# A 16-byte touch of each row of the first weight slot, ahead of everything on ScalarE's DMA queue

**Profiler page.** One profiled execution on the slowest core, in us unless ns is written; L12 is line 12 of the kernel. 1 busy time (PEld: TensorE's weight loads), 2 busy tenths in 40 slices (PEclk: granted clock), 3 DMA queues, 4 the chain that ended last, 5 costly groups with the idle time before them and its releaser, 6 DMA issues.

```text
span 725.6 us, 6480 instructions; the slowest of 8 cores (724.5 to 725.6 us)
## 1 busy us (share of the span) xinstructions
PE 716.1 (99%) x2335; PEld 376.5 (52%) x2335; DVE 441.0 (61%) x1084; ACT 149.9 (21%) x247; POOL 18.2 (3%) x23
## 2 busy tenths in 40 slices
PE   7999999999999999999999999999999999999997
PEld 5987674456664444444444544544444444444443
DVE  1999893889411359999965665667999970000002
ACT  2223545563010221101222422422000000000001
POOL 1130020000000000000000000000000000000000
PEclk9999999999999999999999999999999999999999
DMA  8998999103079999999997887888999999999960
GB/s 233 332 327 267 329 336 344 64 1 115 1 233 334 331 335 302 283 302 305 311 295 262 272 280 255 277 273 265 311 305 303 308 309 306 305 299 313 305 215 29
DMA packets 28863, 191.77 MB, mean 264 GB/s; under 512 B 3472, under 2 KB 3744, under 8 KB 7072
## 3 DMA queue, kind: packets, MB, share of 16 engines
q1 hardware_dynamic: 28544, 191.10, 81.5%
q10 hardware_dynamic: 288, 0.27, 0.1%
HBM read 190.83 MB, written 0.52 MB: 264 GB/s over the span
## 4 chain that ended last, share of the span: by engine, by line
PE 97%; DMA 2%; DVE 0%; SPq 0%; issue 0%; ACT 0%
PE ps L451 44%; PE ps L737 29%; PE ps L511 5%; PE ps L493 4%; PE ps L600 4%; PE ps L581 4%; PE ps L726 2%; DMA ring<-wfront 2%; PE ps L595 1%; PE ps L747 1%; PE ps L462 1%; PE ps L547 0%; PE ps L531 0%; PE ps L687 0%; PE ps L645 0%; PE ps L502 0%
## 5 line engine op out<-in xcount | busy, mean ns | idle before, releaser
L451 PE MATMUL ps<-ring,xnT 128*128 128x512 f32 x576 | 251.5, 594 | 0.0
L737 PE MATMUL ps<-ring,later_turned 128*128 128x512 f32 x464 | 199.3, 592 | 0.0
L451 PEld LDWEIGHTS ps<-ring,xnT 128*128 128x128 f32 x576 | 107.9, 190 | 128.2 <-issue 128.1
L737 PEld LDWEIGHTS ps<-ring,later_turned 128*128 128x128 f32 x464 | 88.2, 190 | 111.0 <-issue 110.5
L1313 DVE STREAM_TRANSPOSE later_turned<-hid 32x256 f32<-32x256 f32 x240 | 104.5, 436 | 3.2
L1358 DVE TENSOR_TENSOR h_own<-ps,h_own 128x512 f32<-128x512 f32 x1 | 0.7, 691 | 119.4 <-PE ps L737 119.4
L1041 DVE SCALAR_TENSOR_TENSOR conv<-u,vec,conv 128x128 f32<-128x128 f32 x240 | 69.1, 364 | 0.0
L911 ACT ACTIVATE hid<-ps,stat 128x512 f32<-128x512 f32 x32 | 22.0, 688 | 179.4 <-PE ps L451 179.4
L1298 DVE TENSOR_TENSOR same<-iota,selT 128x512 f16<-128x512 f16 x32 | 22.0, 688 | 47.2 <-PE ps L726 42.3
L1139 DVE STREAM_TRANSPOSE probsT<-probs 32x512 f32<-32x512 f32 x64 | 45.0, 702 | 2.8 <-ACT probs L842 1.2
L930 ACT ACTIVATE y_sq<-h_own 128x512 f32<-128x512 f32 (+1 forms) x2 | 1.2, 576 | 216.5 <-DVE h_own L1364 216.5
(11 more groups left out here) (203 smaller groups left out, 510.8 us busy)
## 6 DMA issues: line engine op xcount, KB each, us to landing
ring<-utab SPq DMA_DIRECT2D x64, 1024.0 KB, 6.8
ring<-vtab SPq DMA_DIRECT2D x64, 1024.0 KB, 7.0
ring<-wfront SPq DMA_DIRECT2D x35, 1024.0 KB, 14.9
xall<-xall SPq DMA_DIRECT2D x8, 512.0 KB, 27.8
xtok<-xtok SPq DMA_DIRECT2D x8, 512.0 KB, 16.0
wkv<-wkv SPq DMA_DIRECT2D x1, 1280.0 KB, 23.8
ring<-wfront SPq DMA_DIRECT2D x2, 512.0 KB, 8.8
wq<-wq SPq DMA_DIRECT2D x1, 1024.0 KB, 29.0
```

What stands on the lines that cost most here:

```text
L451: last = mm(ps[:, bank, :], lhs[:, c, :], w[:, k, :], start=c == 0, stop=c == KC - 1)
L737: last = mm(ps[:, 6 + k, :], turned_panel(i)[:, n, :], rows[:, k * HALF:(k + 1) * HALF], start=a == 0, stop=a == TILES - 5)
```

**Old kernel.**

- median of 3 executions: 727.64 us (727.36 to 727.76)
- the profiled execution's own time: 727.49 us
- its span, slowest core (core 3): 725.6 us (all cores 724.5 to 725.6)
- TensorE busy: 716.1 us (99%)
- VectorE, ScalarE, GpSimd busy: 441.0, 149.9, 18.2 us
- chain of waits that ended last: PE 97%; DMA 2%
- HBM: 264 GB/s over the span
- granted TensorE clock: 0.998 to 1.000 on every core

**Task.**

```python
def hybrid_layer(x, norm_mix_g, w_in, ...):
    n = rms_norm(x, norm_mix_g)
    z = n @ w_in
    glu_a, glu_b, q_c, c_kv, k_rope, gate_c, gate_m = jnp.split(z, IN_SPLITS, axis=-1)
    y_conv = conformer_conv_branch(glu_a, glu_b, ...)   # u = a * sigmoid(b), causal conv, norm, silu, @ w_pw
    y_mla = mla_branch(q_c, c_kv, k_rope, ...)
    merged = sigmoid(gate_c + b_gate[0]) * y_conv + sigmoid(gate_m + b_gate[1]) * y_mla
    h = x + merged @ w_out
    return h + peer_ffn(rms_norm(h, norm_ffn_g), peer_w_q, peer_sub_keys, peer_u, peer_v)
```

**Change tried.** ScalarE's first instruction is now a DMA of 128 rows of 16 bytes from the first four columns of slot 0's source into a tile of its own, `early`, which nobody computes with. The gain's transfer follows it on the same queue. SyncE waits for it at the end, ahead of its store.

```diff
@@ -271,6 +271,7 @@
     junk = at("junk", [P, HALF], 217)
+    early = at("early", [P, 4], 187)
     turn = at("turn", [P, 2, HEADS * RH], 217)
@@ -285,7 +286,7 @@
-        gain_mix_in=1, vec_in=1, ...
+        early_in=1, gain_mix_in=1, vec_in=1, ...
@@ -426,6 +427,7 @@
         for s in range(S_OUT, SLOTS):
             slot(s)
+        sp.wait_ge(S["early_in"], 16)
         sp.wait_ge(S["final_ready"][1], 1)
         load(out[:, HALF:D], y_out[:, HALF:D], S["y_out"][1])
@@ -757,6 +759,7 @@
             fn(ap, ap, ACT.Sqrt).then_inc(S[out_sem], 1)
 
+        sc.dma_start(early[:], d["wfront"][0, :, 0:4]).then_inc(S["early_in"], 16)
         sc.dma_start(vec[:, 0:KC], d["vecs"][:, 0:KC]).then_inc(S["gain_mix_in"], 16)
         for n in range(2):
             sc.wait_ge(S["xown_in"][n], 16)
```

More of the change, by code:

```diff
@@ L286, in build @@
     names = dict(
-        gain_mix_in=1, vec_in=1, xown_in=2, first_in=1, junk_ready=1, tabs_in=1, slot_in=RING, wq_in=1, wkv_in=1, xall_in=KT, xtok_in=KT, rope_in=1, mask_in=1,
+        early_in=1, gain_mix_in=1, vec_in=1, xown_in=2, first_in=1, junk_ready=1, tabs_in=1, slot_in=RING, wq_in=1, wkv_in=1, xall_in=KT, xtok_in=KT, rope_in=1, mask_in=1,
         wqn_in=1, wqr_in=1, wkT_in=1, wv_in=1, bias_in=1, x_in=1, keys_in=1, gain_in=1, y_out=2,
```

**Predicted.** The prediction took TensorE, busy 99% of the span, to bound the kernel, with the weights bounding it before 14.96 us. Its sum was 727.64 - 0.8 = 726.8 us, range 725.4 to 728.0 us.

**After the run.** Slower: a run takes 3.8% more time than it did.

| | kernel before | changed kernel |
|---|---|---|
| median of seven executions each (the first three of the kernel before are those of the page before) | 727.59 us (727.16 to 727.94, 7) | 755.30 us (754.81 to 860.78, 7) |
| ratio | | 1.0378, 95% interval 1.0361 to 1.0395 |
| profiled execution | 727.49 us, span 725.6 us | 754.81 us, span 753.1 us |

In each of the seven timed executions of the changed kernel at least one pair of neighbouring cores had a mean granted TensorE clock of about 0.96, 16 of the 28 pairs in all (in one execution all four pairs, two of them at 0.84). No execution of the kernel before was longer than 727.94 us. Ratios here leave out executions in which one die ran longer than the other at a lower clock; the two that were left of the changed kernel (754.98 and 755.30 us) had a slow pair on each die.

The account below looks back on a forecast made before the run.

Parts of the forecast that it names:

- TensorE bounds the kernel, and the first weights bound TensorE until slot 1: Whole span: TensorE busy 99%; before 14.96 us it waits 1.18, 0.67 and 0.44 us for wfront transfers.
- The first half of slot 0 is slow because of first reads of the weights, and a touch takes 0.8 us of that out: Kernel start: a cost of first wfront reads, paid once; reading earlier beside xown saves a guessed 0.8 us, at most 2.29 us.
- The 25 GB/s that the prediction started from: First half of slot 0: engines move 25 GB/s while it is the transfer in turn, against 445 GB/s at 10 us.
- The gain moves by one issue, 0.40 us, and stays 3.5 us off the path: ScalarE's queue: one more issue of about 0.40 us delays the gain; xgain is ready 3.5 us before TensorE uses it.
- That this costs nothing: Kernel start: the gain's delay lies off the path, so no cost is set against the 0.8 us in the sum.
- the slack that was counted: Ahead of slot 0: xgain ready at 5.50 us, 3.5 us before TensorE uses it.
- The strongest way to the slower side, one issue passed on whole, 728.0 us: Kernel start: cold reads hold up engines carrying xown and the gain, plus 128 small packets; 0.4 us delay gives 728.0 us.

**Why the prediction was wrong.**

The change put a transfer of 16 bytes of every row of the first weight slot (the touch of slot 0) ahead of the transfer of the first norm's gain on ScalarE's DMA queue. The forecast was 726.8 us. A pair is two neighbouring cores (0 and 1, 2 and 3, and so on); it has fallen when its mean granted clock is under 0.99.

**The main cause of the 755.3 us** is a lower granted clock of TensorE on one to four pairs of cores, about 160 us long and 28 us dear where it was looked at. In the profile of the changed kernel cores 2 and 3 went from 1.00 to 0.81 at 14 us and back at 174 us, their larger matmuls in between took 16 to 18% longer (502 against 432 ns), and they ended at 753.1 us where the other six ended at 724.9 to 726.5 us. Up to the fall, TensorE had run filler matmuls, stood idle for 1.35 and 1.65 us on the two cores, and then run slot 0 without a pause. 0.81 of 2.4 GHz is about 1.94 GHz, between the two levels of 1.2 and 2.4 GHz. **The step of the prediction that failed** is that it had no term for the clock: it took the granted clock of 0.998 to 1.000 in the one profile before as given, and a fallen pair costs 28 us, 35 times its one gain of 0.8 us.

**The changed instructions were not shown to cause it.** Timed twice more, on two chips, beside the kernel before, the changed kernel had such a pair in 12 of 25 executions (14 of 100 pairs), and the kernel before in 32 of 70 over all the comparisons (49 of 280 pairs). The executions in which every core kept its clock had medians of 727.13 and 726.75 us with the change, and 727.17 and 726.83 us without; both ratios were 1.0000 (0.9989 to 1.0012 and 0.9986 to 1.0013). So with the clock kept the change is worth nothing within about 0.1%. The ratio of 1.0378 is one of executions in which pairs had fallen on both dies alike.

**What stays open**: why all seven executions behind the result had a fallen pair and the seven of the kernel before none. At a rate of 12 in 25, seven in a row come by chance about 6 times in 1,000 (0.48 to the seventh power). Pair by pair it is rarer still: 16 of 28 pairs had fallen, where 14 of 100 did later. At that rate, and at the 49 in 280 of the kernel before too, 16 or more come less than once in 100,000 tries if pairs fall independently. So chance at the later rates doesn't explain the first seven; something was different then. Whether it was the chip (which one they ran on isn't known) or the time alone, or the changed start under that condition, no run shows: the changed kernel was not timed again under it. Only the later comparisons say that the change is harmless.

Point by point:

- *TensorE bounds the kernel, and the first weights bound TensorE until slot 1.* Right for the kernel before. With the change the late gain took the weights' place: in the second chip's profile, in which every core kept its clock, seven of eight cores began slot 0 on it, and one wait for weights came after that (0.17 us). Slot 1 began there at 13.68 to 14.27 us, in the kernel before at 13.84 to 14.96 us, and the spans were 724.5 to 725.0 against 724.5 to 725.6 us. In the like profile of the first chip slot 1 began at 13.67 to 14.91 us.
- *The first half of slot 0 is slow because of first reads of the weights, and a touch takes 0.8 us of that out.* The gain of 0.8 us was wrong, and it was the only term of the sum; it was a guess. With the touch the transfers of core 2 still ran at 21, 66 and 128 GB/s from 4 to 7 us, against 37, 111 and 102 before and 463 at 10 us. The 25 GB/s that the prediction started from is the slowest window only; from 5 to 9 us the windows of that core have 90 to 182 GB/s. The time saved was 0.0 us (ratio 1.0000). What makes this stretch slow is still not known; a touch of 16 bytes of the same rows does not help it, and on core 3 it came 0.8 us ahead (its first packet started at 2.31 us, that of slot 0 at 3.15 us).
- *The gain moves by one issue, 0.40 us, and stays 3.5 us off the path.* Wrong by a factor of twelve. The issue moved by 0.44 us, the landing by 4.8 us on core 3 (VectorE started at 9.35 instead of 4.56 us), so the gain came onto the path and TensorE waited for it up to 1.96 us. With the touch reading another tensor the gain landed at 8.7 to 9.3 us all the same, and with the gain first and the touch second it was the touch that took 7.8 to 8.8 us to land; so it is the place on the queue and not what is read. In the kernel before, the gain's 128 small packets ran beside the first half of `xown` (the core's own tokens, the first transfer of SyncE's queue) and ended with it: on core 3 they started between 2.36 and 3.77 us. As second on its queue they ran beside the next transfer of the other queue, the slow first half of slot 0: they started between 3.69 and 8.50 us, and that half's 128 packets between 3.15 and 8.07 us. The Trainium skill, page "DMA: Bandwidth & Descriptors", section "Queues, rings and completion order", says that a DMA engine takes turns between its queues packet by packet. The packets of this trace agree: 98 of that half's 128 packets started in the same stretch as the gain's.
- *That this costs nothing.* It came out so, but by luck and not by the slack that was counted, which was used up. TensorE started up to 1.1 us later (core 5, 9.88 against 8.76 us), and then mostly found the second half of slot 0 and slot 1 already there, so its pauses (0.67 and 0.44 us on core 3 before) shrank or vanished. The late start took the place of waits that TensorE had anyway.
- *The strongest way to the slower side, one issue passed on whole, 728.0 us.* It missed what happened, as the lost time was not in the transfers. The profile of before had a granted clock of 0.998 to 1.000 on every core, and from that the clock was taken as given. Of 47 later executions of that kernel on one chip 20 had a fallen pair, and none of this was in the three executions and one profile that the prediction could see. The range of 725.4 to 728.0 us held the time of the changed kernel with its clock kept (727.13 and 726.75 us), and not the 755.3 us.

Two explanations of the fall did not hold: that it comes of running on without a pause once the late gain is there, and that it comes of the longer idle time ahead of slot 0. A pause of 0.69 to 1.58 us put back into slot 0 left fallen pairs in 5 of 10 executions. Four more filler matmuls, which closed the idle gap ahead of slot 0, left them in 5 of 6. With the gain on time there were some in 5 of 12 and in 1 of 12, and in one of those the clock fell just before 10 us, at the first matmuls of slot 0. What makes a pair fall stays open.

**What to carry to other kernels.**

An all-core kernel near 99% TensorE needs the granted clock of every core and every execution looked at before a difference is put down to an edit: here 28 us belonged to a clock that fell on pairs of cores, and it fell in the kernel before as well (32 of 70 executions). A comparison of one die with the other doesn't find it where both have a fallen pair, and it then looks like a real slowdown; compare the cores that kept their clock instead. And a small transfer issued first on a second DMA queue is not free for what follows on it: here the next one ran beside the large transfer that the other queue had then reached and ended with it, which moved a 4 KB load by nearly 5 us.

**What the runs showed of the hardware.**

- The clock falls by pairs: in every execution with a lower clock both cores of a pair had it, to within 0.003. In the two profiles that caught it, it fell to 0.81, once at 14 us and once just before 10 us, and both times came back 160 us later, in the midst of dense matmuls. A fall of that kind makes a mean of 0.96. Some executions had lower means over the span (0.92, 0.87, down to 0.83), with times of up to 864.39 us.
- The Trainium skill, page "TensorE: Matmul & The Clock Gate", section "Seeing it yourself", tells of a limiter that takes a whole die to 13/16 of the clock when three of its cores run dense matmuls. The level agrees with the 0.81 here. The scope and the condition don't: cores 0 and 1 stayed at 1.000 and 0.999 beside 2 and 3 at 0.958, and all eight ran dense matmuls at 0.997 to 1.000 in 38 of 70 executions of the kernel before. Here the measurement decides.
- A transfer of 2 KB in all, 16 bytes a row, took 3.5 us to land on core 2 when it was first on its queue (issued at 0.75 us), and moved the landing of the one behind it by 4.8 us on core 3. As second on the queue the same transfer took 7.8 to 8.8 us.
- Gain first and touch second was slower than the kernel before, ratio 1.0013 (1.0002 to 1.0023), with slot 1 at 14.08 to 14.96 us against 13.68 to 14.27 us of the changed kernel on the same chip; why 128 rows of 16 bytes there cost more than in front stays open.
